# Decoder step on one core: the load order, the step-size chain and the decay work of the first group are rearranged

## The diff under test

The change has five parts, all in the first 80 us but for the place of two pass-through stores:

1. The queue of loads has x and weight pieces in turn (x, w, x, w, x, w, x, w), and the splits on ScalarE and VectorE follow that order. Two small loads (`dt_bias`, `a_log`) are gone: their values come with `vecs`. The warm-up has 14 matmuls, not 16.
2. VectorE splits units 4, 5 and 6 ahead of the work on the convolution's history, and it reads the step sizes off PSUM behind that work and ahead of the split of unit 7. The first convolution block comes behind the step-size chain instead of inside it.
3. The three parts of `decays` come behind units 7, 8 and 9, not 8, 10 and 11. VectorE reads the cumulative decays off PSUM ahead of the second convolution block and of the pooling history.
4. GpSimd loads `cumbc` of the first group ahead of `dts`, and the two pass-through stores come behind the last group.
5. VectorE waits for `dts` inside the group, and its copy `decc` is made in the last group.

```diff
@@ sync
             for c in range(4):
                 sp.dma_start(flat(resid[:, 4 * c:4 * c + 4, :]), a["xT"][:, c * 4 * T:(c + 1) * 4 * T])\
                     .then_inc(in_x[c], 16)
-                if c < 2:
-                    load(0, c)
-            load(0, 2)
-            load(0, 3)
+                load(0, c)
@@ tensor
-WARM_UP = 16
+WARM_UP = 14
...
             first_bc_units(SETS[0])
             step_sizes()
-            block_units(xH, xL, KT, SETS[1])
-            block_units(xH, xL, KT, SETS[2], between=lambda q: decays({0: 0, 2: 1, 3: 2}[q]) if q != 1 else None)
+            block_units(xH, xL, KT, SETS[1], between=lambda q: decays(0) if q == 3 else None)
+            block_units(xH, xL, KT, SETS[2], between=lambda q: decays(q + 1) if q < 2 else None)
@@ scalar (in the loop over the four pieces of x)
-                if c < 2:
-                    split(1)
-            split(2)
+                split(1)
...
             split(1)
             act.wait_ge(s["dt_u"], 1)
             act.activation(S[:, 6, :], S[:, 5, :], ACT.Ln).then_inc(s["dt_ln"], 1)
-            silus(DESTS[0])
             split(1)
             act.wait_ge(s["dt_ready"], 1)
             act.activation(pxs[:, NSAMP:2 * NSAMP], S[:, 0, SEQ:T], ACT.Exp).then_inc(s["pre_exp"], 1)
             split(2)
             raw_block(1)
+            silus(DESTS[0])
+            split(1)
             silus(DESTS[1])
-            split(4)
+            split(3)
@@ vector
-                if c < 2:
-                    split(1)
-            split(2)
+                split(1)
...
+            split(3)
             dve.wait_ge(in_misc, N_MISC * 16)
             cw = vec[:, 0:CT * CONV_W].rearrange("p (c k) -> p c k", k=CONV_W)
...
-            split(4)
 
             dve.wait_ge(s["dt_psum"], 1)
...
             dve.tensor_tensor(S[:, 2, :], M[0][HEADS:2 * HEADS, 0:T], S[:, 2, :], ALU.add).then_inc(s["dt_z"], 1)
+            split(1)
             step(dve.tensor_scalar(pcol[:, 3:4], pcol[:, 2:3], -1.0, None, ALU.mult))
-            finished(4)
-            conv_block()
             dve.wait_ge(s["dt_exp"], 1)
...
             dve.tensor_scalar(S[:, 0, :], S[:, 7, :], pcol[:, 3:4], None, ALU.mult).then_inc(s["dt_ready"], 1)
-            split(3)
+            split(1)
             finished(4)
             conv_block()
+            split(1)
             dve.wait_ge(s["dA_tok_ps"], 1)
             dve.tensor_copy(flat(dAtok[:, :, :]), M[1][:, 0:2 * HEADS]).then_inc(s["dA_tok"], 1)
             dve.tensor_copy(flat(dttok[:, :, :]), M[1][:, P:P + 2 * HEADS]).then_inc(s["dA_tok"], 1)
+            split(1)
+            dve.wait_ge(s["cum_ps"], 1)
+            dve.tensor_copy(S[:, 1, 0:SEQ], M[0][0:HEADS, 0:SEQ]).then_inc(s["cum_sb"], 1)
+            finished(4)
+            conv_block()
             dve.wait_ge(in_hpool, 16)
...
             split(2)
-            dve.wait_ge(s["cum_ps"], 1)
-            dve.tensor_copy(S[:, 1, 0:SEQ], M[0][0:HEADS, 0:SEQ]).then_inc(s["cum_sb"], 1)
-            split(2)
             dve.wait_ge(s["cumt_ps"], 1)
...
+            split(2)
             finished(4)
             conv_block()
@@ gpsimd
-N_MISC = 8
+N_MISC = 6
...
-            for n, (dst, src) in enumerate(misc):
-                if n == 2:
-                    pool.wait_ge(in_x[3], 16)
+            pool.wait_ge(in_x[3], 16)
+            for dst, src in misc:
                 pool.dma_start(dst, src).then_inc(in_misc, 16)
...
+            pool.wait_ge(s["pre_exp"], 1)
+            pool.dma_start(scr_dts, pxs[:, :]).then_inc(s["scr_out"], 16)
             pool.wait_ge(s["cum_sb"], 1)
             pool.dma_start(scr_cum, S[:, 1, 0:SEQ]).then_inc(s["scr_out"], 16)
-            pool.wait_ge(s["pre_exp"], 1)
-            pool.dma_start(scr_dts, pxs[:, :]).then_inc(s["scr_out"], 16)
             pool.wait_ge(s["scr_out"], 32)
-            for half in range(2):
-                src = scr_dts.rearrange("(t h) k -> h t k", h=2)[half:half + 1]
-                pool.dma_start(dts[64 * half:64 * half + 64, :, :], src.to_broadcast([64, YT, 2 * NSAMP]))\
-                    .then_inc(s["dts_in"], 16)
-            pool.dma_start(o["pass_conv"], a["state_conv"][:, 1:CONV_W - 1, :]).then_inc(s["outs"], 16)
-            pool.dma_start(o["pass_pool"], a["state_pool"][:, 1:POOL_HIST, :]).then_inc(s["outs"], 16)
...
+            cum_rows(0)
+            for half in range(2):
+                src = scr_dts.rearrange("(t h) k -> h t k", h=2)[half:half + 1]
+                pool.dma_start(dts[64 * half:64 * half + 64, :, :], src.to_broadcast([64, YT, 2 * NSAMP]))\
+                    .then_inc(s["dts_in"], 16)
+            group_rows(0)
+            with rounds(pool, GROUPS - 1, t, {}) as i:
+                cum_rows(i + 1)
+                group_rows(i + 1)
+            pool.dma_start(o["pass_conv"], a["state_conv"][:, 1:CONV_W - 1, :]).then_inc(s["outs"], 16)
+            pool.dma_start(o["pass_pool"], a["state_pool"][:, 1:POOL_HIST, :]).then_inc(s["outs"], 16)
```

More of the change, by code:

```diff
@@ L60 @@
         ("ln_mix_g", KT), ("ln_mix_b", KT), ("ln_mem_g", KT), ("ln_mem_b", KT),
-        ("ln_ffn_g", KT), ("ln_ffn_b", KT)]
+        ("ln_ffn_g", KT), ("ln_ffn_b", KT), ("dt_bias", 1), ("a_log", 1)]
 VEC_AT, _at = {}, 0
@@ L215, in build @@
         ones = ones_r[:, :].bitcast(F32)
-        vec = alloc(ctx, "vec", [P, NVEC])
+        vec = alloc(ctx, "vec", [P, NVEC + 6])
+        eps = vec[:, NVEC:NVEC + 3]
         phs = alloc(ctx, "phs", [P, KT, NSAMP])
-        eps = alloc(ctx, "eps", [P, 3])
         pivot = alloc(ctx, "pivot", [P, T], F32R)
@@ L953, in _ @@
             act.wait_ge(in_misc, N_MISC * 16)
-            step(act.activation(pcol[:, 2:3], pcol[:, 1:2], ACT.Exp))
+            step(act.activation(pcol[:, 2:3], vec[0:HEADS, VEC_AT["a_log"]:VEC_AT["a_log"] + 1], ACT.Exp))
             split(2)
@@ L1416, in _ @@
                     step(dve.tensor_tensor(chist[:, :, :], chist[:, :, :], ctmp[:, :, :], ALU.add))
-            split(4)
             dve.wait_ge(s["dt_psum"], 1)
-            step(dve.tensor_scalar(S[:, 2, :], M[0][0:HEADS, 0:T], pcol[:, 0:1], None, ALU.add))
+            step(dve.tensor_scalar(S[:, 2, :], M[0][0:HEADS, 0:T], vec[0:HEADS, VEC_AT["dt_bias"]:VEC_AT["dt_bias"] + 1],
+                                   None, ALU.add))
             dve.tensor_tensor(S[:, 2, :], M[0][HEADS:2 * HEADS, 0:T], S[:, 2, :], ALU.add).then_inc(s["dt_z"], 1)
+            split(1)
             step(dve.tensor_scalar(pcol[:, 3:4], pcol[:, 2:3], -1.0, None, ALU.mult))
-            finished(4)
-            conv_block()
             dve.wait_ge(s["dt_exp"], 1)
@@ L1501, in samples_base @@
             def samples_base():
+                dve.tensor_copy(decc[:, :, :].rearrange("p (g b) i -> p g i b", g=GROUPS),
+                                dts[:, :, NSAMP:2 * NSAMP].rearrange("p (g i) b -> p g i b", g=GROUPS))
                 dve.wait_ge(s["bc_ps"], 1)
@@ L1542, in group @@
                 ins.then_inc(s["xw_ready"], 1)
+                dve.wait_ge(s["dts_in"], 32)
                 sl = dts[:, gx:gx + XPG, :] if isinstance(gx, int) else dts[:, bass.ds(gx, XPG), :]
@@ L1602, in _ @@
             dve.wait_ge(s["pre_done"], 1)
-            dve.wait_ge(s["dts_in"], 32)
-            dve.tensor_copy(decc[:, :, :].rearrange("p (g b) i -> p g i b", g=GROUPS),
-                            dts[:, :, NSAMP:2 * NSAMP].rearrange("p (g i) b -> p g i b", g=GROUPS))
             with rounds(dve, GROUPS - 1, t, dict(unit=20, done=20, raw=6, m=8, g=1, xtok=1, cb=1,
@@ L2112, in _ @@
             t = Tallies()
-            misc = ((pcol[:, 0:1], a["dt_bias"]), (pcol[:, 1:2], a["a_log"]), (flat(wdt[:, :, :]), a["wdt"]),
-                    (vec[:, :], a["vecs"]), (flat(hist[:, :, :]), a["hist"]), (ident[:, :], a["ident"]),
+            misc = ((flat(wdt[:, :, :]), a["wdt"]),
+                    (vec[:, 0:NVEC], a["vecs"]), (flat(hist[:, :, :]), a["hist"]), (ident[:, :], a["ident"]),
                     (cmask[:, :], a["cmask"]), (flat(rc[:, :, :]), a["rc"]))
             assert len(misc) == N_MISC
-            for n, (dst, src) in enumerate(misc):
-                if n == 2:
-                    pool.wait_ge(in_x[3], 16)
+            pool.wait_ge(in_x[3], 16)
+            for dst, src in misc:
                 pool.dma_start(dst, src).then_inc(in_misc, 16)
@@ L2140, in alone, with cum_rows @@
                 pool.sem_inc(s["pool_past"], 1)
-            with rounds(pool, GROUPS, t, {}) as g:
+            def cum_rows(g):
                 alone(s["seg_ready"], g * HPG + START["seg_ready"])
@@ L2146, in _, with group_rows @@
                     "(o h) l -> o (h l)", o=1).to_broadcast([P, HPG * SEQ])).then_inc(s["cum_in"], 16)
+            def group_rows(g):
                 alone(s["bc_rows"], g + 1)
@@ L2319 @@
         per_feature(x[n][0]) for n in ("pool_scale", "ln_mix_g", "ln_mix_b", "ln_mem_g", "ln_mem_b", "ln_ffn_g", "ln_ffn_b")]
+    vecs += [np.pad(x[n][0], (0, P - HEADS))[:, None] for n in ("dt_bias", "a_log")]
```

(2 more changed lines are left out.)

## The computation

```python
proj = jnp.einsum('bld,dk->blk', h, lp['w_in'])
u, z, xbc, dt_raw, g_pool, g_ssd = jnp.split(proj, [...], axis=-1)
...
xbc, new_conv_buf = causal_conv(xbc, conv_buf, lp['conv_w'], lp['conv_b'])
dt = jax.nn.softplus(dt_raw + lp['dt_bias'])
a = -jnp.exp(lp['a_log'])
# ssd_chunked, per chunk of 128 tokens and per head:
cum = jnp.cumsum(dt * a, axis=1)
decay = jnp.where(causal, jnp.exp(cum[:, :, None] - cum[:, None, :]), 0.0)
cb = jnp.einsum('blgn,bsgn->blsg', c_k, b_k)
y_diag = jnp.einsum('blsg,blsgh,bsghp->blghp', cb, decay, xdt_k)
...
```

## The kernel as it stood

| | before |
|---|---|
| median of 3 runs | 2169.19 us |
| profiled execution: its own time | 2171.25 us |
| profiled execution: its span | 2169.7 us |
| TensorE matmul busy | 2123.1 us (98% of the span) |
| VectorE busy | 1472.4 us (68%) |
| ScalarE busy | 1137.7 us (52%) |
| mean granted TensorE clock | 0.993 |
| mean DMA rate | 208 GB/s |
| TensorE's share of the chain that ended last | 89% |

### Its profile

One profiled execution on the slowest core, in us unless ns is written; L12 is line 12 of the kernel. 1 busy time (PEld: TensorE's weight loads), 2 busy tenths in 40 slices (PEclk: granted clock), 3 DMA queues, 4 the chain that ended last, 5 costly groups with the idle time before them and its releaser, 6 DMA issues.

```text
span 2169.7 us, 47717 instructions
## 1 busy us (share of the span) xinstructions
PE 2123.1 (98%) x17436; PEld 2096.3 (97%) x17436; DVE 1472.4 (68%) x2354; ACT 1137.7 (52%) x1672; POOL 155.3 (7%) x287
## 2 busy tenths in 40 slices
PE   8899999999999999999999989999999999999997
PEld 8899999999999999999999988999999999999996
DVE  7688778888697988544446674886666666444445
ACT  5565665666555554434344454666666665433333
POOL 0100000000001333000000000001111110000000
PEclk9999999999999999999999999999999999999998
DMA  6545554555556998555555555458878887555552
GB/s 244 191 176 191 185 179 159 176 184 184 173 166 216 319 292 288 178 183 176 182 178 200 191 212 209 155 184 294 283 276 289 282 277 257 180 180 180 177 183 99
DMA packets 123618, 451.78 MB, mean 208 GB/s; under 512 B 15928, under 2 KB 16056, under 8 KB 121976
## 3 DMA queue, kind: packets, MB, share of 16 engines
q1 hardware_dynamic: 100800, 365.08, 48.2%
q0 software_dynamic: 22736, 85.53, 12.6%
HBM read 427.87 MB, written 23.99 MB: 208 GB/s over the span
## 4 chain that ended last, share of the span: by engine, by line
PE 89%; DVE 6%; ACT 2%; DMA 2%; issue 1%; POOL 0%; SPq 0%; DVEq 0%; ACTq 0%; POOLq 0%
PE G L380 25%; PE G L381 25%; PE G L382 24%; PE M L380 3%; PE M L381 3%; PE M L382 3%; DVE sb_wlo L1357 2%; PE M L489 1%; ACT sb_resid L1103 1%; ACT sb_whi L849 1%; PE M L499 1%; DMA sb_cumbc<-scr_cum 1%; DMA sb_resid<-in_xT 0%; DVE sb_resid L1640 0%; DMA sb_rc<-in_rc 0%
## 5 line engine op out<-in xcount | busy, mean ns | idle before, releaser
L1357 DVE TENSOR_TENSOR sb_wlo<-sb_raw,sb_whi 128x1024 fp32r<-128x1024 f32 x688 | 835.8, 1223 | 615.4 <-ACT sb_whi L849 614.6
L849 ACT ACTIVATE sb_whi<-sb_raw 128x1024 fp32r<-128x1024 f32 x688 | 721.3, 1057 | 743.1 <-PE G L382 616.7
L380 PE MATMUL G<-sb_xH,sb_whi 128*128 128x264 f32 (+1 forms) x3072 | 877.6, 286 | 6.4 <-DVE sb_wlo L1357 4.6
L382 PE MATMUL G<-sb_xH,sb_wlo 128*128 128x264 f32 (+1 forms) x3072 | 872.8, 284 | 0.0
L381 PE MATMUL G<-sb_xL,sb_whi 128*128 128x264 f32 (+1 forms) x3072 | 872.4, 284 | 0.0
L380 PEld LDWEIGHTS G<-sb_xH,sb_whi 128*128 128x128 f32 x3072 | 579.2, 189 | 13.3 <-issue 4.8
L381 PEld LDWEIGHTS G<-sb_xL,sb_whi 128*128 128x128 f32 x3072 | 579.0, 188 | 0.1
L382 PEld LDWEIGHTS G<-sb_xH,sb_wlo 128*128 128x128 f32 x3072 | 578.7, 188 | 0.0
L381 PE MATMUL G<-sb_hL,sb_whi 128*128 128x264 f32 x704 | 200.2, 284 | 0.0
L382 PE MATMUL G<-sb_hH,sb_wlo 128*128 128x264 f32 x704 | 199.8, 284 | 0.0
L380 PE MATMUL G<-sb_hH,sb_whi 128*128 128x264 f32 x704 | 199.3, 283 | 0.0
(11 more groups left out here) (368 smaller groups left out, 2973.2 us busy)
## 6 DMA issues: line engine op xcount, KB each, us to landing
sb_raw<-in_wstream SPq DMA_DIRECT2D x688, 512.0 KB, 3.7
sb_st<-in_state_ssd POOLq DMA_DIRECT2D x32, 512.0 KB, 6.0
out_new_ssd_s<-sb_st POOLq DMA_DIRECT2D x32, 512.0 KB, 3.7
sb_tmp<-in_state_ssd POOLq DMA_DIRECT2D x34, 256.0 KB, 4.9
sb_cumbc<-scr_cum POOLq DMA_DIRECT2D x8, 1024.0 KB, 4.8
sb_resid<-in_state_ssd POOLq DMA_DIRECT2D x30, 256.0 KB, 4.4
sb_kc<-in_kc POOLq DMA_DIRECT2D x2, 2048.0 KB, 11.6
sb_vc<-in_vc POOLq DMA_DIRECT2D x2, 2048.0 KB, 10.7
```

What stands on the lines that cost most here:

```text
L380: pe.matmul(out, w, kH, start=start, stop=False)
L382: return pe.matmul(out, wlo[:, slot, col:col + P], kH, start=False, stop=stop)
L849: act.activation(whi[:, slot, :], raw[:, slot, :], ACT.Copy).then_inc(hi_ready, 1)
L1357: dve.tensor_tensor(wlo[:, slot, :], raw[:, slot, :], whi[:, slot, :].bitcast(F32), ALU.subtract)\
```

## Expected

The prediction took TensorE to bound the kernel, so its idle time in the first 85 us counts. 6.6 us at the first head plus 1.75 us of clock made 8.4 off 2169.2: 2160.6 us, range 2157.0 to 2164.2.

## Measured

About level: a run takes 0.27% less time than it did.

The kernel takes 2164.02 us after the change (median of 11 runs, 2162.97 to 2166.61) against 2169.43 us before, run beside it (11 runs, 2168.74 to 2172.51): 5.4 us less, a ratio of 0.9973 with a 95% interval of 0.9965 to 0.9981. The profiled execution took 2163.47 us, its span is 2161.9 us.

A forecast was written before the change was run, and what follows sets the result against it.

The forecast's parts named there:

- The head's wait and the half clock behind it go.: Ahead of TensorE's first head: the 7.2 us wait for the broadcast decays and about 3.5 us at clock 0.50 afterwards both vanish.
- The copy of the decays comes earlier: On VectorE, the decay copy moves from 54.4 to about 47.3 us, its chain losing a convolution block and four splits.
- Alternating the first loads gains about nothing.: At the kernel's start: alternating loads mend only a wait ahead of the step sizes, which the small loads end anyway.
- its way to the other side: Small loads land 1.3 us late, decay-part waits halve the clock, first head waits: near 2172 us; within 0.2% 0.10, slower 0.04.
- The early splits remove unit 4's wait (1.7 us).: On TensorE at unit 4: units 4 to 6 are split early, so the 1.7 us wait for unit 4's remainder goes.
- A new wait of about 2.7 us at the second decay part: TensorE reaches this part behind unit 8 near 42.9 us; VectorE's copy comes near 45.7, a wait of about 2.7 us.
- 6.6 us at the first head, and 1.75 us of half clock behind it.: First head follows unit 16 near 73.0 instead of 79.6, gaining 6.6 us, plus 1.75 us from the removed half clock.

## Looking back

### Why the forecast had the way right and the gain too large

The main cause of the 5.4 us is the broadcast load of the cumulative decays. Before, TensorE stood 7.2 us ahead of the first head until that load had landed, and then ran at a granted clock of 0.50. After the change it doesn't wait there at all and the clock stays at 1.00. With nothing but the load's new place in its queue (and the pass-through stores moved behind the last group) the kernel took 2163.38 us, a ratio of 0.9969 to before, against 0.9973 for the whole change. The forecast was 2160.6 us, a gain of 8.4. That the measured 2164.02 still lies in its range (2157.0 to 2164.2), 0.2 us from the end, is owed to the width of the range, not to the sum. Point by point:

- *The head's wait and the half clock behind it go.* Right. The load took 5.7 us instead of 12.7, and was there 9.5 us before VectorE wanted it.
- *The copy of the decays comes earlier because its chain lost a convolution block and four splits ahead of its first read.* Right in the main, but 48.6 us instead of the 47.3 forecast: VectorE, done with the convolution's history, stood 1.0 us for the late step sizes. And by the trace only three splits left the chain: between the small loads and that read VectorE makes five, before it made eight. Unit 6's still stands in it, at 26.60 us, as ScalarE makes the rounded part behind its own wait for the small loads. The earlier copy was not needed, and nearly enough by itself: with the load put back in its old place and the rest of the change kept, the ratio is 0.9979, so either part removes most of the same wait.
- *Alternating the first loads gains about nothing.* Wrong, and this is the term that was mis-sized: it costs. With the old order of these loads put back and the rest kept, the kernel took 2161.57 us, a ratio of 0.9954 (0.9938 to 0.9971, which overlaps the 0.9965 to 0.9981 of the whole change at the edge), and the first head started at 71.2 us instead of 74.3. The step sizes need the small loads, six on GpSimd's queue. GpSimd issues them when the last piece of x has landed, which the new order puts behind a third weight unit: they leave 1.4 us later and are complete 2.2 us later than with the old order. Against the two profiles of the kernel before they are complete 1.3 and 2.2 us later. TensorE gets to the step sizes somewhat sooner (20.7 instead of 21.2 us), so it stands 4.6 us instead of 1.9 and then computes them at 0.50, in 6.6 us instead of 3.8. The forecast saw that the small loads end this stage; it didn't follow what the new order does to their start, and it placed the risk of a later landing and of a new half clock only in its way to the other side, the half clock there at the decay parts.
- *The early splits remove unit 4's wait (1.7 us).* The wait went, but the unit starts at 31.8 us, not earlier than the 29.4 of before, for the reason above.
- *A new wait of about 2.7 us at the second decay part (the products behind unit 8 that sum the decays up).* It didn't appear, because TensorE came to it at 47.2 us, 4 us later than forecast. It showed when TensorE was sped up: with the old order of the first loads it waited 1.8 us there. With the step sizes moved behind unit 5 it waited 3.4 us at the first decay part and 1.0 at the second, and the first head gained only 1.3 us of the 4.6 us wait and the half clock taken away. VectorE's decay chain is the next limit.
- *6.6 us at the first head, and 1.75 us of half clock behind it.* The trace shows 5.3 us at the first head (79.6 to 74.3). And the 79.6 came from one execution of 2171.25 us, 2 us above the median; a second profile of the kernel before, at 2169.94 us, has 77.5. From there it is 3.2 us at the head, and the half clock from 77.5 to about 81.7 us costs another 2.1: 5.3 us of the 6.5 between this execution and the profiled one after the change (2163.47). The rest comes behind the first head; its cause was not followed. So of the forecast 8.4 us about 2 came from reading a single execution, and about 1.3 from a first head at 74.3 instead of the forecast 73.0, behind the cost at the step sizes that was left out. (8.4 off 2169.2 is also 2160.8, not 2160.6.)

### What to carry to other kernels

When a load that an engine waits for stands behind bulk transfers in its queue, move it ahead of them first: here that alone gave the whole gain, and the rearranged computation on top of it added nothing that the runs can tell. An earlier start of the bounding engine is worth nothing in front of a wait that ends at a fixed time, and here it even cost, as the order that brought it delayed the loads that end the wait and the clock fell in the meantime. Take the base of a sum from more than one execution where transfers set the time.

### What the runs showed of the hardware

A wait costs more than it lasts when the clock falls in it. After 4.6 us of waiting for the small loads TensorE ran at a granted clock of 0.50 until about 31 us; with the old order of the first loads it waited 1.9 us in the same place and stayed at 1.00. The 32 records of the step sizes took 6.6 us and 3.8 us. The Trainium skill, "TensorE: Matmul & The Clock Gate", section "What's actually happening", says that the clock has two states, 1.2 and 2.4 GHz, and that the slow one is the default, which activity lifts. The traces here agree: nearly all two-us windows stand at 0.50 or 1.00, those between hold a change from one to the other, and after the change the clock came back to 1.00 near 31 us, while TensorE worked on the step sizes.

The small loads, 1.6 MB in six transfers on GpSimd's queue, shared the DMA engines with the weight units that SyncE's queue had in flight. The last, 32 KB, took 9.4 us while these engines were full (share 1.02 to 1.03 from 20 to 24 us), and after the change four weight units issued between 12 and 27 us took 7.7 us in the median, against 4.7 over the first 100 us. The Trainium skill, "DMA: Bandwidth & Descriptors", section "Queues, rings and completion order", says that each DMA engine takes turns between its queues, packet by packet, and that a transfer's semaphore write comes only after every earlier write of that engine, across its queues. That fits the 9.4 us; no run here separates the turns from the late semaphore write.

Whether two loads of 0.2 KB each at the very start cost anything stays open. With them (two profiles of the kernel before, one with only the load's place changed) ScalarE got the second piece of x at 9.50, 8.06 and 8.22 us; without them, with the same first four loads in the same order, at 7.46, 7.53, 7.61, 7.93 and 7.97 us in five profiles. The groups don't overlap, but only 0.1 us lies between them, less than either group's own spread.
